# Values' PSUM banks and weight transfers in another order, and the exchanged queries copied by GpSimd

## The chip, the core and the metric

The kernel runs on one core of a Trainium2 chip. Its engines are TensorE (PE: matmuls), VectorE (DVE), ScalarE (ACT), GpSimd (POOL) and SP, which here only issues transfers (DMAs) between DRAM and the on-chip memory, SBUF. Matmuls write to PSUM, eight banks of 128 x 512 fp32. Each engine works through its own list of instructions in order, and engines wait for one another through semaphores. The metric is the device time of one execution in microseconds (us).

## The reference, cut to what matters

Two layers run over 1024 latent tokens (a grid of 16 x 64) and 256 context tokens of width 1024. Layer 0 is grouped-query attention, layer 1 neighbourhood attention; the change touches layer 1 alone. Its core is:

```python
q, k, v, g = jnp.split(h @ w_in, [NA_WIDTH, 2 * NA_WIDTH, 3 * NA_WIDTH], axis=-1)   # 16 heads of 64
s_loc = jnp.einsum('bqhd,biqjhd->bhqij', q_r, k_win) * scale + bias                  # 8 x 16 keys about each query
s_ctx = jnp.einsum('bqhd,bchd->bhqc', q_r, k_c) * scale                              # 256 context keys
p = jax.nn.softmax(jnp.concatenate([s_loc, s_ctx], axis=-1), axis=-1)
o = einsum(p_loc, v_win) + einsum(p_ctx, v_c)
y = (o * jax.nn.silu(g)) @ w_out
x = rms_norm(x + gate * y, final_g)
```

## The kernel before, in words

Every fp32 matrix is split into a high part (rounded to the matmul's fp32r type) and a low part (the rest), and a product is three matmuls: high by high, high by low, low by high.

**Second projections** (`out_and_second_projections`, from line 1209). Twelve pairs of 128-column blocks of `w_in` are computed, four each of queries (q), gates (g) and keys (k), in the order q g q g q g q g k k k k. Each pair from the third on takes seven products of a Strassen-like scheme; VectorE adds them up from PSUM (`add16`, `add11`, `add22`, `add12`, `add21`, lines 1961 to 1993), ScalarE and VectorE write the high and low parts into one of three staging slots, and SP stores them in DRAM (`store`, line 1441). A head pair's queries are stored in `kq` twice: once with the high part of each head on the first 64 partitions and the low part on the last 64, and once with the two halves exchanged, so that two matmuls of 128 rows give the whole product. `ITEM_DMAS` (line 1191) holds the number of stores of an item, from which the waits for a free staging slot are counted.

**Values.** Then 40 blocks of values (v) follow: four groups of 256 columns (i), ten tiles of tokens each (t), 24 matmuls of 256 columns a block (lines 1682 to 1703). Block u writes to the bank `V_RING[u % 6]`. The first six blocks wait for the last readers of their banks: 6 and 7 held the last pair's context keys, 0, 1, 2 and 3 its products. Later blocks wait until VectorE has read the block six before (`vout`). After block 2 eight transposes turn the second layer's gate row. ScalarE copies each block's high part to one of three staging slots (line 1864), VectorE its low part (line 2081), and SP stores it; block u waits for the store of block u - 3. The weights of the four groups are transferred by `v_weights(i)` (line 1429), cast by ScalarE (`v_high`, line 1807: the next group's after block 3 of a group) and their low part is made by VectorE (`v_low`, line 2018: after block 5).

**The order on SP** is written out by hand. At the end of the last key pair: the first stores of the pair, `v_weights(0)` ahead of them, then `restore()` (two halves of the activations come back from DRAM; needed by block 6), the rest of the pair's stores, `v_weights(1)`, `v_weights(2)`, and in the values' loop the store of each block, `v_weights(3)` after block 10, the eight pieces of the last layer's output weights after blocks 1, 3, ... 15 (`last_weights`, which GpSimd scales and splits, lines 2133 to 2139), and after block 30 `first_inputs`: keys, first queries and bias of the next stage, when GpSimd has scaled all eight pieces.

**Neighbourhood stage** (`neighbourhood_and_out`, line 2148). 32 units (four column strips s, eight head pairs i) of four steps. Unit u uses slot u % 2 of a key and query buffer. For each unit SP loads keys and queries (`kq_in`, line 2240, which waits until the scores of unit u - 2 are done), two bias tables, values and the gate. In step p TensorE computes the scores (line 2282), turns the probabilities of step p - 2 (line 2294) and multiplies by values; from step 36 on the output projection follows beside. VectorE takes the maximum and the low parts, ScalarE the exponentials and the high parts. GpSimd's loop is over groups of two steps: it multiplies the inverse sums by the gate (line 2553) and the result by them (line 2558), and once a unit splits the result into high and low (lines 2566 and 2568). The next unit's transfers and these steps run one or two units ahead of the output projection.

Of the kernel before, what the change touches and what calls it, by code (L numbers as in the profile page):

```python
# [1189 lines left out]

ITEM_DMAS = [{"q": 8, "k": 4, "g": 1}[kind] for kind, _ in PAIRS2 for _ in range(4 if kind == "k" else 2)]

# [11 lines left out]
def keys_before(j):  # L1204

    return sum(kind == "k" for kind, _ in PAIRS2[:j])


def out_and_second_projections(c, io, consts, mod, qk, hi, lo, wa, w1, keys, bias0, w_out, w, w_out1):
# [58 lines left out]
    with c.scope():  # L1268
# [87 lines left out]
        VB = D // 256  # L1356
        V_RING = (6, 7, 0, 1, 2, 3)

# [25 lines left out]
        with c.block() as block:  # L1384
            @block.sync
            def _(sp):
# [54 lines left out]
                def store(j, i, f=None):  # L1441
# [12 lines left out]
                    for low in range(2):  # L1454
                        for a in range(2):
                            rows, other = slice(64 * low, 64 * low + 64), slice(64 * (1 - low), 64 * (1 - low) + 64)
                            from_ = stage[64 * a:64 * a + 64, PLACE[slot], low * NLAT:low * NLAT + NLAT].bitcast(F32)
                            at = 2 * STRIP_KEYS + 256 * a if kind == "q" else STRIP_KEYS * a + 256 * f
                            from_ = from_.rearrange("p (s n) -> p s n", s=STRIPS)
                            sp.dma_start(io["kq"][m, :, rows, at:at + 256].rearrange("s p n -> p s n"), from_).then_inc(stored[slot], 16)  # L1460
                            if kind == "q":
                                sp.dma_start(io["kq"][m, :, other, at + 512:at + 768].rearrange("s p n -> p s n"),
                                             from_).then_inc(stored[slot], 16)

# [53 lines left out]
                for j in range(NP2):  # L1518
                    if j:
                        rest_of(j - 1)  # L1520
                    if j + 2 < NP2:
                        weights(j + 2)
                    if j < DIRECT:
                        store(j, 0)
                    if j == NP2 - 1:
                        v_weights(0)
                    if PAIRS2[j][0] == "k":
                        store(j, 0, 0)
                        store_ctx(j, 0)
                restore()  # L1530
                rest_of(NP2 - 1)
                v_weights(1)
                v_weights(2)

                def first_inputs():
# [5 lines left out]
                                 io["kc"].rearrange("i p a n -> p i a n")).then_inc(early, 16)  # L1541
                    sp.dma_start(keys[:, NH * NCTX:NH * NCTX + KQ].bitcast(F32), io["kq"][0, 0]).then_inc(early, 16)
                    sp.dma_start(bias0[:, :, NCTX:], io["bias_table"][0, KIND[0]]).then_inc(early, 16)

                for u in range(VB * TT):
                    v_store(u)
                    if u == TT:
                        v_weights(3)
                    if u == 3 * TT:
                        first_inputs()  # L1550
                    if u % 2 == 1 and u // 2 < KT:
                        last_weights(u // 2)
                for i in range(3):
                    sp.wait_ge(vst[i], v_stored_by(VB * TT + (i - VB * TT) % 3))
                sp.wait_ge(early, 48)

            @block.tensor
            def _(pe):
# [123 lines left out]
                for i in range(VB):  # L1682
                    _, vwhi, vwlo = v_buffers(i)
                    pe.wait_ge(vl, i + 1)
                    for t in range(TT):
                        u = i * TT + t
                        if u >= len(V_RING):
                            pe.wait_ge(vout, u - len(V_RING) + 1)
                        elif V_RING[u] in (6, 7):
                            pe.wait_ge(ctl, 2 * keys_before(NP2) - 1 + u)  # L1690
                        elif V_RING[u] == 0:
                            pe.wait_ge(c12, NP2 - DIRECT)
                        if u == CT + 4:
# [450 lines left out]

KQ = 2 * STRIP_KEYS + 4 * 256


def neighbourhood_and_out(c, io, consts, keys, bias0, w_hi, w_lo):
# [17 lines left out]
    with c.scope():  # L2166
        S, TB = c.ps("nS", [P, 2, 512]), c.ps("nTB", [P, 2, 512])
        O, acc = c.ps("nO", [P, 2, 512]), c.ps("nacc", [P, 2, 512])
        gl, zero = c.sem("gain_in"), c.sem("bias_zeroed")
        qkl, vl = [c.sem(f"qk_in{i}") for i in range(2)], [c.sem(f"v_in{i}") for i in range(2)]  # L2170
# [60 lines left out]
        with c.block() as block:  # L2231
            @block.sync
            def _(sp):
# [6 lines left out]
                def kq_in(u):  # L2240
                    s, i, slot = u // PAIRS, u % PAIRS, u % 2
                    if u >= 2:
                        sp.wait_ge(qkd, 4 * (u - 2) + 4)
                    sp.dma_start(kq[:, slot, :].bitcast(F32), io["kq"][i, s]).then_inc(qkl[slot], 16)

# [26 lines left out]
            def _(pe):  # L2272
                def scores(p):
                    s, i, a, f, slot = place(p)
                    if p % 4 == 0 and p:
                        pe.wait_ge(qkl[slot], 16 * (p // 8 + 1))
                    if p:
                        pe.wait_ge(mxd, p)
# [245 lines left out]
            def _(pool):  # L2524
# [3 lines left out]
                def root(tile):  # L2528
# [4 lines left out]
                    for n in range(3):  # L2533
# [8 lines left out]
                        pool.tensor_tensor(y, y, t, ALU.mult).then_inc(rootd if n == 2 else rcd, 1)  # L2542

                for gr in range(STEPS // 2):
                    s, i, a, _, slot = place(2 * gr)
                    if gr >= 24 and gr % 8 == 0:
                        root(gr // 8 - 3)
# [23 lines left out]
def backbone(nc, io, stop=None):  # L2571
    with ExitStack() as stack:
# [13 lines left out]
        io["gd"] = scratch("gate_scratch", [KT, P, T])  # L2586
        io["kq"] = scratch("kq_scratch", [PAIRS, STRIPS, P, 2 * STRIP_KEYS + 4 * 256])
        io["kc"] = scratch("k_ctx_scratch", [PAIRS, P, 2, NCTX])
# [74 lines left out]
```

## Time and profile before

| what | value |
|---|---|
| median of three runs | 1593.0 us (1592.8 to 1593.66) |
| profiled execution, its time | 1590.65 us |
| profiled execution, its span (first to last instruction) | 1588.9 us |
| granted TensorE clock, mean over the span | 0.987 |
| second projections, values, neighbourhood stage (from, to) | about 833 to 1092, 1095 to 1220, 1225 to 1589 us |

All rows below come from the profiled execution; their times count from the start of its span. A row of a timeline gives the start of an instruction (or of several alike, "x4"), how long it took, engine, line, operation, what it writes and reads, and in brackets how long its engine had been without work before it and what released it. "PEclk" is the clock granted to TensorE as a share of full speed; 1.00 is 2.4 GHz and 0.50 is 1.2 GHz. Busy spans of matmuls overlap, since matmuls are pipelined; the distance between starts is what one costs.

### The profile page before, as it was taken

Reading aid. Unit: us, or ns where it says so; the run is one execution under the profiler, and the core shown is the slowest. Engines: PE = TensorE matmul, PEld = TensorE weight load, DVE = VectorE, ACT = ScalarE, POOL = GpSimd, SP = SyncE. Lnnn points to the kernel's source line nnn. Section 1 sums busy time; section 2 is a strip of 40 time slices with the busy share of each in tenths; the row PEclk is TensorE's granted clock in tenths of the full one; section 3 lists DMA queues with packets and bytes.
Section 4 is the critical chain, followed back from the end, with each engine's and each line's share of the span. In section 5 each row is a group of like instructions: output and inputs, shape, how many; then the busy total and the mean of one; then the engine's idle time right before and its main releaser. Section 6 shows DMA issues by size and latency. Waiting matters only on the chain. (4 is left out here: it accounts for less than half of the span.)

```text
span 1588.9 us, 26222 instructions
## 1 busy us (share of the span) xinstructions
PE 1529.0 (96%) x9584; PEld 1327.2 (84%) x9584; DVE 923.5 (58%) x2024; ACT 812.3 (51%) x1860; POOL 395.5 (25%) x445
## 2 busy tenths in 40 slices
PE   6899999999999999989999999999898999999998
PEld 4677778898899989978888888888898889999996
DVE  4622212115888888864438966574221887787773
ACT  5322121215777777755554343343211887777773
POOL 1111100001222211110012333230560343444442
PEclk9999999999999999999999999999999999999999
DMA  9455521326310055015225576677946999999982
GB/s 361 147 168 172 178 63 46 117 77 192 94 23 13 17 176 177 18 49 155 80 90 156 158 219 197 194 212 229 290 118 213 309 309 288 289 287 283 276 261 67
DMA packets 204195, 268.74 MB, mean 169 GB/s; under 512 B 33458, under 2 KB 166148, under 8 KB 199940
## 3 DMA queue, kind: packets, MB, share of 16 engines
q1 hardware_dynamic: 201620, 258.68, 53.4%
q10 hardware_dynamic: 2448, 8.39, 1.8%
q8 instruction: 77, 1.26, 0.3%
q14 instruction: 50, 0.41, 0.1%
HBM read 195.72 MB, written 87.15 MB: 178 GB/s over the span
## 5 line engine op out<-in xcount | busy, mean ns | idle before, releaser
L496 PE MATMUL pp<-h_hi,w_hi 128*128 128x512 f32 (+1 forms) x408 | 147.9, 363 | 0.6 <-DVE w_lo L645 0.6
L1067 ACT ACTIVATE prob<-S,nm,qk_inv 128x512 f32<-128x512 f32 (+1 forms) x208 | 146.3, 707 | 3.5 <-DVE nm L1003 3.5
L2445 DVE CUSTOM_DVE_ANT_0 nprob<-nS,bias_set 128x640 f32<-128x640 f32 x128 | 105.1, 821 | 69.6 <-PE nS L2283 47.8
L498 PE MATMUL pp<-h_hi,w_lo 128*128 128x512 f32 (+1 forms) x408 | 144.6, 354 | 0.0
L497 PE MATMUL pp<-h_lo,w_hi 128*128 128x512 f32 (+1 forms) x408 | 144.4, 354 | 0.0
L2364 ACT CAST npt_hi<-nTB 128x256 fp32r<-128x256 f32 (+1 forms) x256 | 103.4, 426 | 58.8 <-PE nTB L2294 55.1
L1021 DVE TENSOR_TENSOR ptlo<-TB,pthi 128x512 fp32r<-128x512 f32 (+1 forms) x192 | 114.7, 597 | 29.8 <-ACT pthi L1079 27.9
L1079 ACT CAST pthi<-TB 128x512 fp32r<-128x512 f32 (+1 forms) x192 | 99.3, 517 | 63.1 <-PE TB L948 62.7
L996 DVE TENSOR_REDUCE mx<-S 128x1 f32<-128x512 f32 (+1 forms) x208 | 116.6, 580 | 10.7 <-PE S L940 9.3
L2458 DVE TENSOR_TENSOR npt_lo<-nTB,npt_hi 128x256 fp32r<-128x256 f32 (+1 forms) x256 | 115.1, 482 | 2.7 <-ACT npt_hi L2364 1.4
L565 ACT CAST w_hi<-w_raw 128x1024 fp32r<-128x1024 f32 x16 | 16.8, 1048 | 194.4 <-PE pp L498 165.1
L2355 ACT ACTIVATE nprob<-nprob,selector 128x640 f32<-128x640 f32 x128 | 106.6, 833 | 10.2 <-DVE selector L2445 9.4
L948 PE MATMUL TB<-ident,prob 128*128 128x128 f32 x672 | 108.6, 274 | 1.8 <-ACT prob L1067 0.8
L1608 PE MATMUL p<-h_hi,w_hi 128*128 128x512 f32 (+1 forms) x288 | 105.5, 366 | 1.3 <-POOL w_lo L2100 1.3
L1609 PE MATMUL p<-h_lo,w_hi 128*128 128x512 f32 (+1 forms) x288 | 105.3, 366 | 0.0
L1610 PE MATMUL p<-h_hi,w_lo 128*128 128x512 f32 (+1 forms) x288 | 105.3, 366 | 0.0
L2319 PE MATMUL nO<-npt_hi,v_strip 128*128 128x256 f32 (+1 forms) x384 | 102.6, 298 | 1.9 <-DMA gate_in<-gate_scratch 1.9
L1698 PE MATMUL p<-wv_hi,h_hi 128*128 128x256 f32 x320 | 93.0, 291 | 7.6 <-DVE k_ctx_stage L2016 3.4
L496 PEld LDWEIGHTS pp<-h_hi,w_hi 128*128 128x128 f32 x408 | 77.1, 189 | 26.1 <-issue 15.1
L2294 PE MATMUL nTB<-ident,nprob 128*128 128x128 f32 x640 | 96.6, 278 | 1.5 <-DVE npt_lo L2458 0.6
L970 PE MATMUL O<-pthi,v_hi 128*128 128x256 f32 x320 | 95.2, 298 | 0.0
L1699 PE MATMUL p<-wv_lo,h_hi 128*128 128x256 f32 x320 | 92.4, 289 | 0.0
(310 smaller groups left out, 4427.6 us busy)
## 6 DMA issues: line engine op xcount, KB each, us to landing
kq_scratch<-p_stage SPq DMA_DIRECT2D x128, 256.0 KB, 4.1
keys<-kq_scratch SPq DMA_DIRECT2D x32, 1024.0 KB, 5.8
bias_set<-bias_scratch SPq DMA_DIRECT2D x64, 384.0 KB, 6.9
wside<-in_mod_w SPq DMA_DIRECT2D x17, 1024.0 KB, 5.0
v_strip<-v_scratch SPq DMA_DIRECT2D x128, 128.0 KB, 5.7
bias_scratch<-bias_wide_scratch SPq DMA_DIRECT2D x16, 768.0 KB, 10.8
w_raw<-in_na_w_in SPq DMA_DIRECT2D x11, 1024.0 KB, 7.3
w_raw<-in_ga_w_in SPq DMA_DIRECT2D x9, 1024.0 KB, 5.1
```

The lines of the kernel that those rows point to most:

```text
L496: pe.matmul(acc, whi[:, k, ws], hi[:, k, a:a + width], start=(k == 0), stop=False)
L497: pe.matmul(acc, whi[:, k, ws], lo[:, k, a:a + width], start=False, stop=False)
L498: last = pe.matmul(acc, wlo[:, k, ws], hi[:, k, a:a + width], start=False, stop=(k == KT - 1))
L948: last = pe.transpose(TB[:, no % 2, b * P:(b + 1) * P], prob[:, p % 5, a + b * P:a + (b + 1) * P], consts["ident"][:, :])
L996: dve.tensor_reduce(mx[:, p % 5, k:k + 1], S[:, score_bank(p, k), 0:n], AX, ALU.max).then_inc(mxd, 1)
L1021: dve.tensor_tensor(lo[:, blocks, :], TB[:, no % 2, 0:n].rearrange("p (b q) -> p b q", q=P), hi[:, blocks, :], ALU.subtract).then_inc(lod, 1)
L1067: act.activation(prob[:, p % 5, a:a + n], S[:, score_bank(p, k), 0:n], ACT.Exp, bias=nm[:, p % 5:p % 5 + 1], scale=q_scale(h - 1, p) if p ...
L1608: pe.matmul(to, h, mov[0], start=begin, stop=False)
L1609: pe.matmul(to, h, mov[1], start=False, stop=False)
L1610: return pe.matmul(to, l, mov[0], start=False, stop=end)
L2355: act.activation(pr, pr, ACT.Exp, scale=-1.0, bias=nm[:, p % 4:p % 4 + 1], accum_out=sums[:, p % 8:p % 8 + 1]).then_inc(expd, 1)
L2458: dve.tensor_tensor(ptlo[:, p // 2 % 2, to, :], TB[:, k, 0:n * P].rearrange("p (b q) -> p b q", q=P), pthi[:, p // 2 % 2, to, :], ALU.subt ...
```

## The change

Three edits. The values' banks are used in the order 2, 0, 1, 6, 3, 7, each with the wait that frees it. The values' weights and the pieces of the last weights are issued at other places of SP's order: `v_weights(1)` before `restore()`, `v_weights(2)` after the store of block 6, the pieces of the last weights after blocks 7, 9, ... 21. And the exchanged copy of the queries is no longer stored in DRAM: a unit's transfer brings 1536 columns a partition and not 2048, and GpSimd copies each half of the partitions to the other half, a unit ahead (`swap`); the scores wait for it. The first unit's exchanged copy is brought by two transfers of 64 partitions in `first_inputs`.

```diff
-ITEM_DMAS = [{"q": 8, "k": 4, "g": 1}[kind] for kind, _ in PAIRS2 for _ in range(4 if kind == "k" else 2)]
+ITEM_DMAS = [{"q": 4, "k": 4, "g": 1}[kind] for kind, _ in PAIRS2 for _ in range(4 if kind == "k" else 2)]
...
-        V_RING = (6, 7, 0, 1, 2, 3)
+        V_RING = (2, 0, 1, 6, 3, 7)
...
-                            if kind == "q":
-                                sp.dma_start(io["kq"][m, :, other, at + 512:at + 768].rearrange("s p n -> p s n"),
-                                             from_).then_inc(stored[slot], 16)
...
+                v_weights(1)
                 restore()
                 rest_of(NP2 - 1)
-                v_weights(1)
-                v_weights(2)
...
-                    sp.dma_start(keys[:, NH * NCTX:NH * NCTX + KQ].bitcast(F32), io["kq"][0, 0]).then_inc(early, 16)
+                    sp.dma_start(keys[:, NH * NCTX:NH * NCTX + KQ_IN].bitcast(F32), io["kq"][0, 0]).then_inc(early, 16)
+                    for x in range(2):
+                        sp.dma_start(keys[64 * x:64 * x + 64, NH * NCTX + KQ_IN:NH * NCTX + KQ].bitcast(F32),
+                                     io["kq"][0, 0, 64 - 64 * x:128 - 64 * x, 2 * STRIP_KEYS:]).then_inc(early, 16)
...
                 for u in range(VB * TT):
                     v_store(u)
+                    if u == 6:
+                        v_weights(2)
                     if u == TT:
                         v_weights(3)
                     if u == 3 * TT:
                         first_inputs()
-                    if u % 2 == 1 and u // 2 < KT:
-                        last_weights(u // 2)
+                    if u >= 7 and u % 2 == 1 and u // 2 - 3 < KT:
+                        last_weights(u // 2 - 3)
...
                         elif V_RING[u] in (6, 7):
-                            pe.wait_ge(ctl, 2 * keys_before(NP2) - 1 + u)
-                        elif V_RING[u] == 0:
-                            pe.wait_ge(c12, NP2 - DIRECT)
+                            pe.wait_ge(ctl, 2 * keys_before(NP2) - 7 + V_RING[u])
+                        else:
+                            pe.wait_ge({2: p16d, 0: c11, 1: c22, 3: c12}[V_RING[u]], NP2 - DIRECT)
...
+KQ_IN = 2 * STRIP_KEYS + 2 * 256
...
-                    sp.dma_start(kq[:, slot, :].bitcast(F32), io["kq"][i, s]).then_inc(qkl[slot], 16)
+                    sp.dma_start(kq[:, slot, 0:KQ_IN].bitcast(F32), io["kq"][i, s]).then_inc(qkl[slot], 16)
...
                     if p % 4 == 0 and p:
                         pe.wait_ge(qkl[slot], 16 * (p // 8 + 1))
+                        pe.wait_ge(turnd, 2 * (p // 4))
...
+                def swap(u):
+                    if u >= UNITS:
+                        return
+                    slot = u % 2
+                    pool.wait_ge(qkl[slot], 16 * (u // 2 + 1))
+                    for x in range(2):
+                        pool.tensor_copy(kq[64 * x:64 * x + 64, slot, KQ_IN:],
+                                         kq[64 - 64 * x:128 - 64 * x, slot, 2 * STRIP_KEYS:KQ_IN]).then_inc(turnd, 1)
+                        pool.wait_ge(turnd, 2 * (u - 1) + x + 1)
+
+                pool.wait_ge(zero, SETS - 1)
+                swap(1)
                 for gr in range(STEPS // 2):
                     s, i, a, _, slot = place(2 * gr)
+                    if a == 0:
+                        if gr:
+                            pool.wait_ge(old, gr // 2)
+                        swap(gr // 2 + 2)
```

## Rows read from the trace of the kernel before

**Rows 1.** Page, part 1: engine, busy us (share of the span), instructions.

```profile
PE 1529.0 (96%) x9584; PEld 1327.2 (84%) x9584; DVE 923.5 (58%) x2024; ACT 812.3 (51%) x1860; POOL 395.5 (25%) x445
```

**Rows 2.** Windows, second projections: busy us (instructions) by engine, clock, DMA share, GB/s.

```profile
840.00:1080.00 240.00, 240.00 (x1137) 201.86 (x1136) 176.42 (x274) 98.06 (x187) 70.94 (x51) 1.00 0.64 188
```

**Rows 3.** Waits of TensorE from 1080 us on: line, releaser, total us, times, longest.

```profile
PE p L1698 <- DVE k_ctx_stage L2016: 3.4, 1, 3.4
...
PE nO L2319 <- DMA gate_in<-gate_scratch: 1.9, 3, 1.1
```

**Rows 4.** Timeline of TensorE in the values: start, us, line, form, [idle, releaser].

```profile
1095.15 0.56 PE L1698 MATMUL p<-wv_hi,h_hi 128*128 128x256 f32 x1 [3.35 <-DVE k_ctx_stage L2016]
...
1101.05 0.40 PE L1698 MATMUL p<-wv_hi,h_hi 128*128 128x256 f32 x1
...
1126.53 0.39 PE L1698 MATMUL p<-wv_hi,h_hi 128*128 128x256 f32 x1 [1.66 <-DVE v_stage L2081]
...
1132.23 0.58 PE L1698 MATMUL p<-wv_hi,h_hi 128*128 128x256 f32 x1 [2.56 <-DVE wv_lo L2021]
...
1135.17 0.41 PE L1699 MATMUL p<-wv_lo,h_hi 128*128 128x256 f32 x1
```

**Rows 5.** Windows, the values and the first strip; columns as in rows 2.

```profile
1095.00:1098.00 3.00, 2.85 (x13) 2.88 (x14) 1.94 (x6) 0.00 (x0) 0.00 (x0) 0.50 0.26 66
...
1101.40:1110.00 8.60, 8.60 (x75) 8.60 (x74) 1.79 (x5) 1.76 (x3) 0.00 (x0) 1.00 1.04 344
...
1125.00:1127.00 2.00, 0.47 (x4) 0.47 (x5) 0.42 (x1) 1.36 (x2) 0.00 (x0) 1.00 0.83 315
...
1250.00:1300.00 50.00, 48.58 (x370) 43.31 (x370) 43.67 (x126) 45.13 (x115) 23.45 (x35) 1.00 1.04 317
```

**Rows 6.** Timeline of VectorE in the values.

```profile
1090.44 2.29 DVE L2021 TENSOR_TENSOR wv_lo<-w_raw,wv_hi 128x2048 fp32r<-128x2048 f32 x1 [4.28 <-ACT wv_hi L1813]
...
1099.36 0.42 DVE L2016 TENSOR_TENSOR k_ctx_stage<-p,k_ctx_stage 128x256 fp32r<-128x256 f32 x1 [2.42 <-ACT k_ctx_stage L1805]
...
1129.01 3.16 DVE L2021 TENSOR_TENSOR wv_lo<-wv_raw,wv_hi 128x2048 fp32r<-128x2048 f32 x1
```

**Rows 7.** Timeline of ScalarE in the values.

```profile
1125.64 0.37 ACT L1864 CAST v_stage<-p 128x256 fp32r<-128x256 f32 x1 [16.99 <-DMA v_ctx_scratch<-v_stage]
```

**Rows 8.** Timeline of SP's transfer issues before the first value stores.

```profile
1114.20 1.82 SPq L1438 DMA_DIRECT2D wv_raw<-in_na_w_in  x2
1116.06 3.59 SPq L1477 DMA_DIRECT2D v_ctx_scratch<-v_stage  x2
```

**Rows 9.** GpSimd's forms: durations min/median/max; then one pass in its timeline.

```profile
L2566 POOL CAST on_hi<-n_o x32: 396/397/399, 1249.9 to 1562.0; 128x256 fp32r<-128x256 f32 x32
...
L2137 POOL CAST w_last_hi<-w_last_raw x8: 1036/1037/2982, 1130.1 to 1175.6; 128x1024 fp32r<-128x1024 f32 x8
...
1141.41 2.40 POOL L2135 TENSOR_TENSOR w_last_raw<-w_last_raw,gate_row 128x1024 f32<-128x1024 f32 x1
```

**Rows 10.** Timelines of SP, GpSimd and TensorE in the neighbourhood stage.

```profile
1243.59 0.32 SPq L2244 DMA_DIRECT2D keys<-kq_scratch  x1
...
1250.42 0.74 POOL L2568 TENSOR_TENSOR on_lo<-n_o,on_hi 128x256 fp32r<-128x256 f32 x1
...
1252.08 0.32 SPq L2244 DMA_DIRECT2D keys<-kq_scratch  x1
...
1253.07 0.35 PE L2282 MATMUL nS<-keys 128*128 128x256 f32 x1
...
1253.38 0.73 POOL L2558 TENSOR_TENSOR n_o<-silu_pad,n_inv 64x256 f32<-64x256 f32 x1 [1.26 <-issue]
...
1324.01 0.73 POOL L2568 TENSOR_TENSOR on_lo<-n_o,on_hi 128x256 fp32r<-128x256 f32 x1
...
1328.31 0.28 PE L2282 MATMUL nS<-keys 128*128 128x256 f32 x1
```

**Rows 11.** Line 2244, the key transfers: us from issue to landing.

```profile
DMA to landing us min/median/max: 4.6/5.7/10.4
```

More of the change, by code:

```diff
@@ L1455, in store @@
                         for a in range(2):
-                            rows, other = slice(64 * low, 64 * low + 64), slice(64 * (1 - low), 64 * (1 - low) + 64)
+                            rows = slice(64 * low, 64 * low + 64)
                             from_ = stage[64 * a:64 * a + 64, PLACE[slot], low * NLAT:low * NLAT + NLAT].bitcast(F32)
@@ L1550, in _ @@
                         first_inputs()
-                    if u % 2 == 1 and u // 2 < KT:
-                        last_weights(u // 2)
+                    if u >= 7 and u % 2 == 1 and u // 2 - 3 < KT:
+                        last_weights(u // 2 - 3)
                 for i in range(3):
                     sp.wait_ge(vst[i], v_stored_by(VB * TT + (i - VB * TT) % 3))
-                sp.wait_ge(early, 48)
+                sp.wait_ge(early, 80)
             @block.tensor
@@ L2168, in neighbourhood_and_out @@
         O, acc = c.ps("nO", [P, 2, 512]), c.ps("nacc", [P, 2, 512])
+        turnd = c.sem("q_swapped")
         gl, zero = c.sem("gain_in"), c.sem("bias_zeroed")
@@ L2586, in backbone @@
         io["gd"] = scratch("gate_scratch", [KT, P, T])
-        io["kq"] = scratch("kq_scratch", [PAIRS, STRIPS, P, 2 * STRIP_KEYS + 4 * 256])
+        io["kq"] = scratch("kq_scratch", [PAIRS, STRIPS, P, KQ_IN])
         io["kc"] = scratch("k_ctx_scratch", [PAIRS, P, 2, NCTX])
```

## The prediction

> **What bounds the kernel now.** I read the engines' shares first: TensorE is busy 96% of the span [rows 1], so a change can only save what TensorE waits, or runs at the low clock. While the second projections run, TensorE is busy for 240.00 of 240.00 us [rows 2]; the query stores lie there, so halving them can save nothing directly. From the values to the end, TensorE's waits are the next view [rows 3]: 3.4 us for the context keys' lower half, and 1.9 us for transfers early in the neighbourhood stage. Third, TensorE in order of time [rows 4]. The first value block starts at 1095.15 after 3.35 us without work, so the products had ended at 1091.80. It starts at half clock: granted 0.50 [rows 5], the 1.2 GHz level, up to about 1101.2. There 13 matmuls fill 2.85 us, 0.214 us each with some of the last one's tail, against 75 in 8.60 at 1.00 [rows 5], 0.115 (some of these are narrower; the neighbouring rows give 0.12). The slow stretch of 1095.15 to 1101.3 holds 29 matmuls; at 0.12 they take 3.5 us instead of 6.1: 2.7 us lost beside the wait. Later block 9 waits 1.66 us to 1126.53 at full clock, and block 10 waits 2.56 us to 1132.23 and then runs 15 matmuls slowly, to 1135.4: 1.4 us more. In the first strip of the neighbourhood stage the DMA engines are full (share 1.04, 317 GB/s) [rows 5].
>
> **The start of the values.** The old first bank waits for the context keys (their transfer, then two copies). The new first banks 2, 0 and 1 hold results whose readers finish before or during the wait, and bank 6 becomes the fourth block. What is late next is the first weights' lower half on VectorE: 1090.44 + 2.29 = 1092.73 [rows 6]. So TensorE starts at about 1092.8, a wait of 1.0 instead of 3.35: 2.4 us gained. A wait of 1.66 left the clock at 1.00 [rows 4, 5], so I take no slow stretch: 2.7 us more. TensorE is then 5.1 us ahead. Bank 7 is free when the second context pair is split, at 1099.8 [rows 6], bank 3 sooner; at 2.9 us a block they are reached after 1104.
>
> **What takes some of it back.** There are three staging slots, so block 3's copy on ScalarE waits until block 0's store has landed. That copy ran at 1125.64 [rows 7]; the store was issued at 1116.06 [rows 8], behind the restored halves, the last key stores and two 1 MB weight transfers at 1114.20. Of the weights the change moves one ahead of the restored halves (still ahead of the store) and the other behind block 6's store; the first two 512 KB pieces of the last weights go behind block 7. So 1 MB less lies ahead: at 344 GB/s [rows 5] 3.0 us, the low end. The high end: SP comes to the store 0.9 us sooner and it lands as the transfers with no weights ahead do, some 4 to 5 us instead of 9.6, which is 5.5 us. I take 4.0: block 3's copy at 1121.6. VectorE's part and the release took 0.9 (1125.64 to 1126.53), so block 9 starts at 1122.5; TensorE comes to it at 1124.87 - 5.1 = 1119.8 and waits 2.7 us. Thus about half of the head start is lost here.
>
> Block 10 needs the second weights' lower half. From block 3's copy to its end went 1132.17 - 1125.64 = 6.53 us, of which VectorE's subtraction took 3.16, beside GpSimd's first work on the last weights; the same operation alone took 2.29 [rows 6]. The last weights now come after block 7, so 6.53 - 0.87 = 5.66, and block 10 starts at 1127.3 instead of 1132.23: **4.9 us** gained. The two waits together (2.7, then 1.9) are like those of before (1.66, then 2.56), so I take the same slow stretch, 1.4 us, and no difference; between none (+1.4) and one of 29 matmuls (-1.3) lies the range of this term.
>
> Costed at nothing: the restored halves, now behind one more 1 MB, land at most 3 us later and are needed by block 6 at 1111, which has the slack up to block 9's wait. The third weights land some 10 us after block 6's store, near 1140, and are needed at 1156. GpSimd starts on the last weights some 10 us later, near 1137; its work of 8 x (2.40 + 1.04 + 2.40) = 47 us [rows 9] then ends near 1185, before SP asks for it at block 30 (1127.3 + 1.4 + 21 x 2.88 = 1189). Without that cover the first keys would land late, but nine blocks, 26 us, follow before the stage ends. Issue time on SP shrinks by 32 stores, one transfer is split into three.
>
> **GpSimd's copy.** Per unit two copies of 64 x 512, no row of which exists. By GpSimd's casts, 0.397 us for 256 columns and 1.037 for 1024 [rows 9], one takes 0.61, plus 0.08 between: 1.4 us for a pair with its last signal. 31 pairs are 43 us of an engine busy 25%. What matters is the path: keys landed, copies, then TensorE's scores. GpSimd comes free for unit 3 when unit 0's lower half is done, at 1250.42 + 0.74 = 1251.16; the scores start at 1253.07 [rows 10]: 1.91 us for the pair, and so for the 7 units 3 to 9 of the first strip. For unit 11 it is 1328.31 - 1324.74 = 3.57, and about so for the 22 later units. The keys, issued at 1243.59 [rows 10], have until 1251.7 for that, 8.1 us; the median lands in 5.7, the longest takes 10.4 [rows 11], and a quarter of the bytes goes. So a pair of 1.4 us hides, with 0.5 us to spare. Behind it on GpSimd waits the gate product of the next group, whose follower found GpSimd idle for 1.26 us [rows 10]: the pair shifts it by 1.4, which reaches the next by 0.1. Bounds: below nothing, 0; above, a two-input pass of 1024 columns takes 2.40 us [rows 9], so 1.3 us a copy, 2.7 a pair and 0.8 x 7 = 6 us of stalls. I take 0, since a copy is nearest to a cast.
>
> GpSimd's pass is its own case in the Trainium skill (GPSIMD Engine Reference, section 5.1): in ordinary element-wise work each core handles its own 16 partitions. A copy from one half of the partitions to the other does not fit that; no run here shows it. By that the pair would cost as in the slower rival.
>
> **The smaller key transfers.** A unit moves 2688 KB before and 2432 KB after. At 8.5 us a unit (key transfers issued at 1243.59 and 1252.08 [rows 10]) that is 324 GB/s, what the full engines moved (317), against 293 afterwards. So the late transfers that TensorE waited for (1.9 us, 3 times) should come in time: **1.9 us** gained; 0 if other transfers set them, 2.5 if the neighbouring gaps go too.
>
> **The sum.** 4.9 + 1.9 = 6.8 us. The profiled execution took 1590.65 us with a span of 1588.9; it lies 2.35 under the median of the three runs, 1593.0, whose spread is 0.9. From the profiled time that gives 1583.9, on the runs' median 1586.2, which I forecast as the time that is comparable.
>
> **Rivals.** *The head start is given back* (16%): block 0's store lands no sooner, because the stores of keys and not the weights hold the queue. Then block 10 moves only by the 0.9 us of the undisturbed subtraction, and the keys give 0 to 1.9: 1590 to 1592. For it speaks that some 2 MB of key stores lie ahead either way; against it, that the store was issued right behind two weight transfers and took 9.6 us.
>
> *The copy stalls TensorE, slower* (8%): the pair outlasts its window. A copy above 0.9 us begins to cost in the first strip, at 1.4 it has eaten the gain, and at 1.75 the other 22 units stall too. The price is GpSimd's slowest cast, 2.98 us [rows 9]: a pair 6.1, so 4.2 x 7 + 2.5 x 22 = 84 us, about 1670; at 2.0 us a copy (2.3 x 7 + 0.7 x 22 = 31 us, less 6.8) 1617. Against it: 32 casts of the last stage all took 0.396 to 0.399 beside a busy VectorE.
>
> *No clock loss at all* (14%): the store lands 5.5 us sooner or more, block 9's wait shrinks under 1.7 and the clock stays up. 1.5 + 1.4 more, about 1583.
>
> **How the numbers follow.** The forecast case has 62% and its own range is 1584 to 1588.5 (terms: store -1 to +1.5, clock -1.3 to +1.4, keys -1.9 to +0.6). The 80% range is 1582.5 to 1590.5: it takes in the better case and half of the given-back one. About 0.2%, 3.2 us, is what a measurement tells from no change. Faster by that needs under 1589.8: 62 + 14 + 2 = 78%; within it 13%; slower 9%, the stalls and a little more.
>
> **What would show it.** Right: the first value block at about 1.0 us after the last product at 1.00 clock, block 9's wait 2 to 3 us, block 10 some 5 us earlier; VectorE's second weights near 2.3 us; copies of 0.6 us and no wait of the scores for GpSimd; no wait for the gate transfer. Wrong: a wait of the scores for GpSimd's copy, a copy near 1 us or above, a slow stretch at the first block, or block 9 waiting up to the old time.

## The result, and the profile after

The changed kernel takes 1582.2 us, the median of five runs (1580.62 to 1582.54), against 1593.0 of the kernel before (1591.91 to 1596.68): a ratio of 0.9928, 95% interval 0.9914 to 0.9942, or 10.8 us. The forecast was 1586.2 with a range from 1582.5; the direction was right, the gain 4 us larger, and the range missed it by 0.3 us. Its profiled execution took 1582.35 us; that of before had 1590.65, so one pair of profiles shows only 8.3.

The page of the changed kernel, its first lines (because of the edits, lines of the second layer are numbered one to four higher than before in what follows, seven to ten higher in e10):

```profile
span 1580.5 us, 26316 instructions
...
PE 1525.3 (97%) x9584; PEld 1323.0 (84%) x9584; DVE 926.1 (59%) x2024; ACT 811.8 (51%) x1860; POOL 432.9 (27%) x507
```

TensorE's waits from the values on (line, releaser, total us, times, longest), to set beside [rows 3]:

```profile
PE p L1699 <- DVE wv_lo L2022: 1.8, 2, 1.5
PE p L1699 <- DVE v_stage L2082: 1.4, 1, 1.4
PE nTB L2298 <- DVE npt_lo L2462: 0.8, 5, 0.2
```

The wait for the context keys is gone, and so is that for the gate transfer. TensorE in order of time, as [rows 4], the starts of the first, tenth and eleventh value block (0, 9 and 10):

```profile
1092.07 0.39 PE L1699 MATMUL p<-wv_hi,h_hi 128*128 128x256 f32 x1 [0.37 <-DVE wv_lo L2022]
...
1120.50 0.39 PE L1699 MATMUL p<-wv_hi,h_hi 128*128 128x256 f32 x1 [1.38 <-DVE v_stage L2082]
...
1125.10 0.39 PE L1699 MATMUL p<-wv_hi,h_hi 128*128 128x256 f32 x1 [1.47 <-DVE wv_lo L2022]
```

Windows over these waits, behind them and over 50 us of the first strip, columns as in [rows 2]:

```profile
1091.70:1101.00 9.30, 8.93 (x74) 8.93 (x75) 6.08 (x17) 3.47 (x11) 0.00 (x0) 1.00 0.42 121
...
1118.00:1120.50 2.50, 1.12 (x11) 0.91 (x9) 0.42 (x1) 0.89 (x2) 0.00 (x0) 1.00 0.85 284
1122.00:1125.10 3.10, 1.63 (x15) 1.43 (x13) 3.01 (x4) 0.70 (x3) 0.00 (x0) 1.00 0.60 144
1125.10:1128.00 2.90, 2.90 (x24) 2.90 (x25) 1.13 (x3) 0.74 (x2) 0.00 (x0) 1.00 0.79 189
1241.60:1291.60 50.00, 49.33 (x380) 44.29 (x379) 44.55 (x130) 46.13 (x119) 30.58 (x46) 1.00 1.01 297
```

The values start after 0.37 us at full clock, and both later waits, 1.38 and 1.47 us, leave the clock at 1.00. In the first strip the transfers run at 297 GB/s and not 317, still with a share of 1.01. VectorE's two splits of weights, block 3's copy on ScalarE, and SP's issues ahead of it, to set beside [rows 6 to 8]:

```profile
1089.72 2.29 DVE L2022 TENSOR_TENSOR wv_lo<-w_raw,wv_hi 128x2048 fp32r<-128x2048 f32 x1 [3.67 <-ACT wv_hi L1814]
...
1122.76 2.28 DVE L2022 TENSOR_TENSOR wv_lo<-wv_raw,wv_hi 128x2048 fp32r<-128x2048 f32 x1
```

```profile
1119.61 0.37 ACT L1865 CAST v_stage<-p 128x256 fp32r<-128x256 f32 x1 [16.72 <-DMA v_ctx_scratch<-v_stage]
```

```profile
1108.62 6.59 SPq L1460 DMA_DIRECT2D kq_scratch<-p_stage  x8
1115.26 2.05 SPq L1474 DMA_DIRECT2D v_ctx_scratch<-v_stage  x2
1117.35 9.29 SPq L1478 DMA_DIRECT2D v_scratch<-v_stage  x10
1126.68 0.59 SPq L1438 DMA_DIRECT2D wv_raw<-in_na_w_in  x1
```

Block 0's store is issued 0.80 us sooner (1115.26 for 1116.06) and block 3's copy, which waits for its landing, runs 6.03 us sooner (1119.61 for 1125.64): some 4.3 us after the issue in place of 9.6. GpSimd's copies, and the key transfers, as [rows 9] and [rows 11]:

```profile
L2555 POOL CAST keys<-keys x62: 606/608/613, 1224.5 to 1531.0; 64x512 fp32r<-64x512 f32 x62
```

```profile
DMA to landing us min/median/max: 3.9/4.6/9.6
```

A copy takes 0.608 us, and TensorE's waits name none of them.

### The profile page after: what moved, and what is told of

Read it like the earlier page. It is cut to its first block and busy times, and to the rows that moved or that the text cites. A ratio compares the mean times of both kernels' runs of the same rounds, so it can differ in the third digit from the quotient of the medians.

```text
span 1580.5 us, 26316 instructions
## 1 busy us (share of the span) xinstructions
PE 1525.3 (97%) x9584; PEld 1323.0 (84%) x9584; DVE 926.1 (59%) x2024; ACT 811.8 (51%) x1860; POOL 432.9 (27%) x507
## 5 line engine op out<-in xcount | busy, mean ns | idle before, releaser
L2324 PE MATMUL nO<-npt_lo,v_strip 128*128 128x256 f32 (+1 forms) x384 | 91.7, 279 | 0.0
## 6 DMA issues: line engine op xcount, KB each, us to landing
bias_scratch<-bias_wide_scratch SPq DMA_DIRECT2D x16, 768.0 KB, 10.8
```

What stands on the lines that cost most here:

```text
L2324: last = pe.matmul(to[:, at:at + width], stat, lo[:, 256 * j + at:256 * j + at + width], start=False, stop=final)
```

## The experiments

Times are medians of the runs. "Before" is the kernel before, run beside it on the same chip. "Values" is how much sooner than in the first profile of before (1224.63) the neighbourhood stage's first score starts, in the one profiled execution. "Unit 31" is the time from that score to the first score of the last unit, from the same profile; the second strip begins at unit 8.

| kernel | time | before | ratio, 95% interval | values, us sooner | unit 31 |
|---|---|---|---|---|---|
| before, first profile | 1593.0 | | | 0 | 317.3 |
| changed | 1582.2 | 1593.0 | 0.9928, 0.9914 to 0.9942 | 8.5 | 317.5 |
| e1 banks alone | 1591.45 | 1595.03 | 0.9990, 0.9974 to 1.0006 | 2.4 | 318.5 |
| e2 order of weights alone | 1588.23 | 1595.03 | 0.9953, 0.9938 to 0.9968 | 6.2 | 323.5 |
| e3 both | 1586.57 | 1595.03 | 0.9946, 0.9931 to 0.9962 | 9.3 | 321.3 |
| e4 copy alone | 1590.58 | 1595.03 | 0.9970, 0.9959 to 0.9981 | -0.2 | 317.4 |
| e5 changed, no copy | 1582.42 | 1593.61 | 0.9934, 0.9915 to 0.9953 | 8.6 | 316.8 |
| e6 changed, full transfers | 1590.73 | 1593.61 | 0.9988, 0.9972 to 1.0005 | 6.1 | 329.3 |
| e7 changed, copies twice | 1588.55 | 1594.56 | 0.9970, 0.9957 to 0.9984 | 8.5 | 323.2 |
| e8 changed, third weights early | 1589.42 | 1593.61 | 0.9970, 0.9955 to 0.9985 | 2.4 | 316.1 |
| e9 changed, last weights early | 1585.08 | 1594.56 | 0.9947, 0.9922 to 0.9973 | 3.0 | 317.3 |
| e10 changed, value stores first | 1578.77 | 1593.61 | 0.9925, 0.9900 to 0.9951 | 11.7 | 315.4 |
| changed, again | 1582.65 | 1594.03 | 0.9935, 0.9913 to 0.9958 | 7.7 | 320.7 |
| e10 again | 1580.69 | 1594.03 | 0.9922, 0.9899 to 0.9945 | 11.0 | 316.1 |
| e11 as e10, without the copy | 1583.42 | 1594.03 | 0.9939, 0.9920 to 0.9959 | 9.9 | 325.9 |
| before, second and third profile (one run each) | 1597.9, 1595.01 | 1594.56 | | 1.6, 2.0 | 326.2, 323.6 |

### The change in its parts

**e1**: the kernel before with the new `V_RING` and its waits alone.

```diff
-        V_RING = (6, 7, 0, 1, 2, 3)
+        V_RING = (2, 0, 1, 6, 3, 7)
...
+                            pe.wait_ge({2: p16d, 0: c11, 1: c22, 3: c12}[V_RING[u]], NP2 - DIRECT)
```

> The new bank order alone, on the kernel before. Theory A (the values are a chain: early start, then block 3's copy waits for block 0's store, which weights hold back): the first block starts near 1092.8 at full clock, but block 9 still waits until about 1126.5, now some 6 us, and block 10 starts near 1132 as before; the time is 1.5 us faster to 1.5 us slower than the kernel before. Rival B (the parts add up): 5 us faster, since the early start of 2.4 us and the 2.7 us of clock are kept.

TensorE's timeline of it, blocks 9 and 10:

```profile
1125.54 0.58 PE L1698 MATMUL p<-wv_hi,h_hi 128*128 128x256 f32 x1 [6.32 <-DVE v_stage L2081]
...
1131.21 0.39 PE L1698 MATMUL p<-wv_hi,h_hi 128*128 128x256 f32 x1 [1.26 <-DVE wv_lo L2021]
```

The head start ends at block 9, which waits 6.32 us for VectorE, and that behind block 0's store. Of the time 3.6 us of median is left, and the interval of the ratio contains 1: no difference is shown. Theory A had the mechanism; the 2.4 us by which the profile's next stage starts sooner lie a little above its 1.5.

**e2**: the kernel before with the weights' new places alone.

```diff
+                v_weights(1)
                 restore()
                 rest_of(NP2 - 1)
-                v_weights(1)
-                v_weights(2)
...
+                    if u == 6:
+                        v_weights(2)
```

(and the pieces of the last weights after blocks 7, 9, ... 21).

> The new order of the weight transfers alone, with the old banks. Theory A: the first block starts at 1095.15 at half clock as before, block 0's store lands near 1120, block 9 has no wait, and block 10 follows it at about 1127.8 at full clock: 5.9 us faster. Rival B: only the later part, 3 to 3.5 us faster.

Block 10 starts at 1127.51 without a wait, though the values began late and at half clock as before; block 3's copy, in the timeline of ScalarE:

```profile
1121.18 0.37 ACT L1865 CAST v_stage<-p 128x256 fp32r<-128x256 f32 x1 [12.61 <-DMA v_ctx_scratch<-v_stage]
```

The next stage starts 6.2 us sooner, where Theory A said 5.9. The later part, the transfers, is thus worth more than the start. The two parts, 2.4 and 6.2, add up to 8.6, next to the 8.5 of the changed kernel.

**e3**: both of these, without GpSimd's copy.

> Banks and weight order together, without GpSimd's copy. Theory A: block 10 starts at about 1125.1 as in the changed kernel, 8.5 us faster than the kernel before; the neighbourhood stage takes its old time. Theory C (the copy and the smaller transfers are worth nothing at the end): the time is that of the changed kernel, within 1 us. Rival D (they are worth the 2 us by which the medians move more than the profiles): 2 us or more slower than the changed kernel.

The values gain what they gain in the changed kernel or 0.8 us more. Its median is 8.5 us below the kernel before; the rest, to the 10.8 of the changed one, is missing, which leans to Rival D. But the medians come from different chips, and the intervals of the two ratios overlap, so e3 doesn't decide it.

**e4**: GpSimd's copy and the smaller transfers on the kernel before.

```diff
-                    sp.dma_start(kq[:, slot, :].bitcast(F32), io["kq"][i, s]).then_inc(qkl[slot], 16)
+                    sp.dma_start(kq[:, slot, 0:KQ_IN].bitcast(F32), io["kq"][i, s]).then_inc(qkl[slot], 16)
...
+                        swap(gr // 2 + 2)
```

> GpSimd's copy with the smaller transfers alone, banks and weight order as before. Theory C: within 1 us of the kernel before, with units 7 to 10 of the neighbourhood stage some 2 us ahead and this given back by unit 31. Rival D: 2 us or more faster, with the lead kept to the end.

Here both were wrong in part. Unit 31 comes at 317.4, no sooner than in the first profile of before, as Theory C said; yet the median is 4.5 us below the kernel before on the same chip (interval 3.0 to 6.5), as Rival D said. Both can hold only if the profile of before was a good execution in this stage.

### What the key transfers cost

**Before, again**: the unchanged kernel, profiled twice more.

> The kernel before once more, for a second profile. Theory J (with full key transfers the first strip's late transfers differ from one execution to the next, and the profile first shown had few): the values end within 1 us of the first profile, and unit 31 starts 318 to 324 us after the stage's first score instead of 317.3. Rival M (executions differ everywhere alike): the difference of the span is spread over all stages.

> A third profile of the kernel before. Theory J: the values end within 1 us of the first profile and unit 31 starts 318 to 324 us after the first score. Rival M: the difference of the span is spread over all stages.

The second profile, TensorE's timeline: the first score, a wait in unit 9, and the first score of unit 31:

```profile
1223.03 0.55 PE L2282 MATMUL nS<-keys 128*128 128x256 f32 x1 [4.37 <-PEq L126]
...
1313.47 0.36 PE L2319 MATMUL nO<-npt_hi,v_strip 128*128 128x256 f32 x1 [3.45 <-DMA gate_in<-gate_scratch]
...
1549.22 0.28 PE L2282 MATMUL nS<-keys 128*128 128x256 f32 x1
```

Unit 31 starts 326.2 us after the first score, a little above the expected range, and 323.6 in the third profile; in the first it was 317.3. The values end 1.6 and 2.0 us sooner, also a little more than was expected. Theory J holds in that most of the difference lies in one place, but that place isn't the first strip: units 8 and 9, the first of the second strip, take 5.2 and 5.8 us more than in the first profile, the eight units of the first strip 3.2 and 0.8.

The long wait is the same one in both: the product of unit 8 waits for that unit's values and gate (one count covers six transfers; the gate is the last of them), 3.45 us, and 3.42 in the third profile, against 1.06 in the first. It costs more than its length. The third profile, the product and the window behind it, columns as in [rows 2]:

```profile
1310.16 0.55 PE L2319 MATMUL nO<-npt_hi,v_strip 128*128 128x256 f32 x1 [3.42 <-DMA gate_in<-gate_scratch]
...
1310.10:1316.00 5.90, 5.84 (x24) 5.48 (x24) 1.77 (x5) 1.14 (x3) 0.40 (x1) 0.50 1.00 269
```

Behind this wait TensorE runs 5.9 us at half clock, which loses about 2.9 us more (an estimate: half of the stretch). In all eight profiles with full transfers the longest wait of the stage for transfers is the one for unit 8, 1.06 to 4.04 us.

**e5 and e6** part the copy from its benefit. In e5 the scores use the queries' plain half twice, which leaves the exchanged half out of the computation; in e6 the exchanged half is stored and loaded in full, and GpSimd copies the same values over it.

```diff
-                    q1, q2 = kq[:, slot, at:at + P], kq[:, slot, at + 512:at + 512 + P]
+                    q1, q2 = kq[:, slot, at:at + P], kq[:, slot, at:at + P]
```

(e5, with `swap` and the wait for `turnd` removed; below, e6's load.)

```diff
-                    sp.dma_start(kq[:, slot, 0:KQ_IN].bitcast(F32), io["kq"][i, s]).then_inc(qkl[slot], 16)
+                    sp.dma_start(kq[:, slot, :].bitcast(F32), io["kq"][i, s]).then_inc(qkl[slot], 16)
```

> The changed kernel without GpSimd's copy: the scores use the queries' plain half twice, so the exchanged half is left out of the computation. It shows the smaller transfers alone. Theory E (the transfers of the first strip are what the edit repairs, and the copy hides): TensorE waits for no gate transfer, unit 31 starts 315 to 317.5 us after the stage's first score, the time is that of the changed kernel to 2 us less. Rival F (the copy costs on the path): 3 us or more less than the changed kernel.

> The changed kernel with the exchanged queries stored and loaded in full as before, and GpSimd's copy made over them all the same (it writes the same values): the copy without its benefit. Theory E: the waits for gate transfers come back, 2 to 5 us in the first strip's last units, unit 31 starts 318 to 324 us after the first score, and the median is 2 to 5 us above the changed kernel. Rival G (the smaller transfers are worth nothing, the medians only drift): within 1 us of the changed kernel.

Without the copy the time stays at a ratio of 0.9934, and unit 31 at 316.8, 0.7 us sooner: Rival F falls, and the copy is hidden but for a small rest. (The gate transfers are waited for even here, 1.6 us in two waits, so "no wait" was too strong.) The rest shows in units 24 to 27, where no transfer is late. Their first and last boundary, the first score of units 24 and 28, in the changed kernel and then in e5:

```profile
1458.34 0.29 PE L2286 MATMUL nS<-keys 128*128 128x256 f32 x1
...
1501.24 0.28 PE L2286 MATMUL nS<-keys 128*128 128x256 f32 x1
```

```profile
1457.91 0.28 PE L2285 MATMUL nS<-keys 128*128 128x256 f32 x1
...
1500.63 0.28 PE L2285 MATMUL nS<-keys 128*128 128x256 f32 x1
```

That is 42.90 us with the copy and 42.72 without. The eight profiles with the copy (e7 aside) have 42.86 to 42.93 there, the eight without it 42.68 to 42.72, and e7, with two copies, 43.43. If every unit pays its quarter of the 0.2 us, the copy costs about 1.5 us in all (an estimate); by which path is not shown.

In e6, with the copy and full transfers, TensorE's waits:

```profile
PE nO L2323 <- DMA gate_in<-gate_scratch: 8.5, 6, 4.0
...
PE nS L2286 <- POOL keys L2555: 0.8, 1, 0.8
```

The late transfers are back with 8.5 us, and most of the gain is lost: the median lies 8.5 us above the changed kernel's (8.3 above e5's, on the same chip), more than the expected 2 to 5, with a ratio of 0.9988 against 0.9928. Rival G falls.

**e7**: each copy made twice.

```diff
-                    for x in range(2):
+                    for x in range(4):
+                        h = x // 2
```

(with `h` in place of `x` in the slices, and the counts of `turnd` doubled.)

> The changed kernel with each of GpSimd's copies made twice, so a unit's pair takes about 2.7 us instead of 1.4. Theory E (the pair has 1.9 us in the first strip and 3.3 to 3.6 later): the scores of units 3 to 9 wait for GpSimd 0.8 to 0.9 us each, 5 to 6.5 us in all, later units for nothing; 4 to 6.5 us slower than the changed kernel. Rival K (a wait of GpSimd is absorbed by the slack of the steps around it): under 2 us slower.

TensorE's timeline in the first strip, and its waits:

```profile
1245.49 0.36 PE L2286 MATMUL nS<-keys 128*128 128x256 f32 x1 [0.73 <-POOL keys L2556]
1254.66 0.36 PE L2286 MATMUL nS<-keys 128*128 128x256 f32 x1 [0.72 <-POOL keys L2556]
```

```profile
PE nS L2286 <- POOL keys L2556: 4.3, 6, 0.7
```

Waits of up to 0.73 us at the units of the first strip, 4.3 us in all, and none for GpSimd later: unit 31 comes 5.7 us later than with one copy, and the time, 6.35 us above the changed kernel's on another chip, is near the upper end of Theory E. The window of 1.9 us for the pair [rows 10] is where the forecast put it.

**Changed again, e10 again, e11**, on one chip; e11 is e10 below without the copy and with full transfers.

> The changed kernel once more, beside the next two on one chip. Theory E: unit 31 starts within 1 us of 317.4 us after the stage's first score, as in the first profile, and the median is 10 to 12 us below the kernel before. Rival M (every execution differs alike): unit 31 at 319 or later.

> The stores ahead as in the one before, with banks and weight order, but with the queries' exchanged copy stored and loaded in full, and no copy by GpSimd. Theory E (the smaller transfers remove waits that differ from execution to execution): unit 31 starts 318 to 327 us after the first score, the median is 2 to 6 us above that of the kernel with the copy. Rival G: within 1 us.

The changed kernel's first strip varies too: here unit 31 comes at 320.7, where I had expected 317.4, and this is in its waits:

```profile
PE nO L2323 <- DMA gate_in<-gate_scratch: 2.1, 3, 1.3
```

e11's median is 2.7 us above e10's. In all, eight profiles with full transfers have unit 31 at 317.3 to 329.3, and the eight others, e7 aside, at 315.4 to 320.7. A profile is one execution of a stage that varies this much, so the price is read from medians: 2.7 us (e11 against e10), 4.5 us (e4), and 8.5 us in e6, where the copy also waits for the larger key transfer. The sign is shown by e4 and e6, and e11's medians agree; the size is known no closer.

### What holds back block 0's store

**e8**: the changed kernel with `v_weights(2)` again behind `rest_of`, ahead of the value stores.

```diff
                 rest_of(NP2 - 1)
+                v_weights(2)
...
-                    if u == 6:
-                        v_weights(2)
```

> The changed kernel with the third value weights issued again ahead of the value stores. Theory A: block 0's store is issued about 0.6 us later and lands 3 to 5.5 us later, near 1123 to 1125; block 9 waits 4.5 to 7 us and starts at half clock, block 10 starts near 1128.5 to 1130.5; 4 to 8 us slower than the changed kernel. Rival H (the key stores hold the queue, not the weights): within 1 us of the changed kernel.

SP's issues, block 3's copy, and block 9 on TensorE:

```profile
1114.98 0.86 SPq L1438 DMA_DIRECT2D wv_raw<-in_na_w_in  x1
1115.89 1.89 SPq L1474 DMA_DIRECT2D v_ctx_scratch<-v_stage  x2
```

```profile
1125.16 0.37 ACT L1864 CAST v_stage<-p 128x256 fp32r<-128x256 f32 x1 [22.68 <-DMA v_ctx_scratch<-v_stage]
```

```profile
1126.05 0.58 PE L1698 MATMUL p<-wv_hi,h_hi 128*128 128x256 f32 x1 [7.34 <-DVE v_stage L2081]
```

The store is issued 0.63 us later than in the changed kernel, as expected, and the copy comes 5.55 us later. Block 9 waits 7.34 us and starts at half clock; 6.2 of the 8.5 us are lost. The stores of blocks 0 and 1 (KB, median us from issue to landing) in the kernel before, in the changed kernel and in e8:

```profile
v_ctx_scratch<-v_stage SPq DMA_DIRECT2D x2, 256.0 KB, 8.8
```

```profile
v_ctx_scratch<-v_stage SPq DMA_DIRECT2D x2, 256.0 KB, 4.0
```

```profile
v_ctx_scratch<-v_stage SPq DMA_DIRECT2D x2, 256.0 KB, 8.9
```

One 1 MB transfer issued just ahead of these stores costs them 4.9 us on the way, and the kernel before, with two of them there, was no slower. So the sum of the bytes ahead doesn't tell the price; weights directly ahead hold the queue, and Rival H falls.

**e9**: the changed kernel with the pieces of the last weights after blocks 1, 3, ... 15.

```diff
-                    if u >= 7 and u % 2 == 1 and u // 2 - 3 < KT:
-                        last_weights(u // 2 - 3)
+                    if u % 2 == 1 and u // 2 < KT:
+                        last_weights(u // 2)
```

> The changed kernel with the pieces of the last weights issued after blocks 1, 3, ... 15 again. Theory A: GpSimd starts near 1125 and works beside VectorE's split of the second weights, which takes 2.5 to 3.2 us instead of 2.28; the stores of blocks 2 to 5 come up to 1 us later; block 10 starts 0.5 to 2 us later, the time is 0.5 to 2 us above the changed kernel. Rival L: no difference.

GpSimd and VectorE in order of time, then blocks 9 and 10:

```profile
1126.93 2.98 POOL L2138 CAST w_last_hi<-w_last_raw 128x1024 fp32r<-128x1024 f32 x1
```

```profile
1126.07 2.94 DVE L2022 TENSOR_TENSOR wv_lo<-wv_raw,wv_hi 128x2048 fp32r<-128x2048 f32 x1
```

```profile
1121.81 0.39 PE L1699 MATMUL p<-wv_hi,h_hi 128*128 128x256 f32 x1 [2.04 <-DVE v_stage L2082]
...
1129.07 0.39 PE L1699 MATMUL p<-wv_hi,h_hi 128*128 128x256 f32 x1 [2.62 <-DVE wv_lo L2022]
```

Windows around these two blocks, columns as in [rows 2]:

```profile
1124.00:1127.00 3.00, 2.45 (x12) 2.25 (x11) 1.27 (x2) 0.75 (x2) 2.44 (x2) 0.63 0.92 242
1129.00:1132.00 3.00, 2.93 (x15) 2.93 (x16) 0.39 (x3) 0.37 (x1) 2.92 (x2) 0.60 0.84 270
```

The split takes 2.94 us beside GpSimd, and a GpSimd cast 2.98 beside it, as in [rows 6, 9]. Block 10 starts 4.0 us later than in the changed kernel, and after each of the two waits, of 2.04 and 2.62 us, TensorE soon runs a stretch at half clock (granted 0.63 and 0.60 in the windows); the next stage starts 5.5 us later, of which the second stretch makes 1.5. My expectation had the order of causes and left out the clock. Before, it fell behind the second wait only (1.00 behind 1.66 us, 0.50 behind 2.56); behind the changed kernel's waits (1.38 and 1.47) it did not. The length of one wait doesn't decide it: in e4 block 9 came after 2.67 us without work and ran on at 1.00:

```profile
1126.67:1129.80 3.13, 3.13 (x24) 2.93 (x24) 1.41 (x3) 1.94 (x3) 2.04 (x1) 1.00 0.67 138
```

The median of e9, 1585.08, lies 2.9 us above the changed kernel's, on another chip, and the intervals of the two ratios overlap; what is shown is the profile's 5.5 us.

**e10**: the changed kernel with the first three blocks' stores ahead of the last context and key stores.

```diff
                 restore()
-                rest_of(NP2 - 1)
+                store(NP2 - 1, 1, 1)
+                for u in range(3):
+                    v_store(u)
+                store_ctx(NP2 - 1, 1)
+                store(NP2 - 1, 0, 1)
+                store(NP2 - 1, 1, 0)
```

> The changed kernel with the first three blocks' stores issued ahead of the last context and key stores. Theory A: block 0's store is issued near 1103 and lands near 1110, blocks 9 and 10 wait for nothing, block 10 starts at about 1121.7 instead of 1125.1: 3 to 3.5 us faster than the changed kernel. Rival I (what was held back moves on: the second weights or the restored halves come late instead): block 6 or block 10 waits, less than 1 us faster.

> The first three blocks' stores ahead of the last key stores, once more. Theory A: no wait in blocks 9 and 10, the next stage starts 3 us sooner than in the changed kernel, and the median is 3 to 4 us below it on the same chip. Rival I: less than 1 us below it.

The first value stores on SP, block 3's copy, and the only wait of the values:

```profile
1103.29 2.05 SPq L1474 DMA_DIRECT2D v_ctx_scratch<-v_stage  x2
```

```profile
1112.31 0.37 ACT L1871 CAST v_stage<-p 128x256 fp32r<-128x256 f32 x1 [9.23 <-DMA v_ctx_scratch<-v_stage]
```

```profile
PE p L1705 <- DVE wv_lo L2028: 0.3, 1, 0.3
```

Issued at 1103.29, the store lands by 1112.3, and blocks 9 and 10 wait for nothing; the next stage starts 3.2 us sooner than in the changed kernel. The medians are 1578.77, and 1580.69 on the second chip, where the changed kernel has 1582.65: 2.0 us less, between theory and rival. It is the fastest of the kernels tried, though the interval of its ratio overlaps that of the changed kernel. (One of its first runs took 1590.58, which the ratio in the table counts and the median passes over.)

## Why the prediction was wrong

**The start of the values** was right: a wait of 0.37 us (1.0 forecast, since the first weights' split ended 0.7 us sooner in this execution) and full clock.

**"I take 4.0: block 3's copy at 1121.6"** is the first step that failed. It came at 1119.61, 6.0 us sooner, beyond the high end of 5.5. Both ends were named, and I chose between them. The low end priced a weight transfer by its bytes, 3.0 us; e8 shows that one directly ahead of the store costs 5.5 us (0.6 of it because the store is issued later), as the high end had it. The other weight transfer, "still ahead of the store", had landed at 1102.4, 13 us before the store was issued.

**"So I take the same slow stretch, 1.4 us"** failed with it: the waits came to 1.38 and 1.47 in place of 2.7 and 1.9, and the granted clock stayed at 1.00. The two together make the values' gain 8.5 us for 4.9. This was the rival "No clock loss at all", given 14% and a time of about 1583. VectorE's split took 2.28 us, as forecast. Against the two later profiles of before, whose values end sooner, the gain is 6.5 to 6.9, and 5.7 to 6.1 with the changed kernel's second profile: above 4.9 in every pairing.

**The smaller key transfers, "1.9 us gained"**: the step that sized the term by one profile failed. Between the two first profiles the lead is 2.2 us at unit 10 and nothing at unit 31; between medians the edit is worth 2.7 to 8.5. The term counted TensorE's waits alone; where the wait for unit 8 is long, half clock follows it.

**"It lies 2.35 under the median"** is the same error in the sum. I carried that difference to the forecast as a constant. The two later profiles of before spend 6 to 9 us more in the neighbourhood stage than the first, mostly on the late transfers of unit 8 and the half clock behind them; the gap between profile and median was thus at least in part what the edit removes. In the first pair of profiles the total of 8.3 us is close to the sum of 6.8 partly by luck: the values gave 8.5, the transfers nothing. The measured 10.8, and 11.4 on another chip, lie within what the parts allow (5.7 to 8.5 and 2.7 to 8.5); a closer split is not shown.

**The copy** took what was worked out: 0.608 us for 0.61, and TensorE's waits name it only in the changed kernel's second profile (0.2 us in all), apart from e6 and e7. "I take 0" was a little low: 0.2 us per four units, about 1.5 in all by estimate, as under e5. For the slower rival the page on GpSimd (Trainium skill, GPSIMD Engine Reference, section 5.1) was the ground that element-wise work keeps to a core's own partitions; this copy from one half of the partitions to the other took 0.606 to 0.613 us in 62 cases, as a cast of its length by [rows 9] would, so the measurement decides against a price for the crossing. **The rival that gives back the head start** did not come: e1 has it, without the weights' order.

What stays open: why unit 8's transfers come late in one execution and not in another, and by which path a copy that no score waits for costs 0.2 us per four units. That price accounts for about half of the 1.8 us which the changed kernel's first profile loses to that of before from unit 12 to unit 31.

## What to carry to other kernels

A store that frees a buffer is worth more in the queue than a load that is needed later, so place each by when it is waited for. An early start helps only as far as the next ring, here three staging slots, reaches; look for that wait before counting the head start. And where a stage is bound by full transfer engines, take more than one profile of it before pricing a wait, since a difference between profile and median can be the very wait that the change removes.

## What the runs showed of the hardware

A weight transfer of 1 MB issued directly ahead of a 256 KB store made it land 5.5 us later (e8; 4.9 of it between issue and landing), though at 344 GB/s [rows 5] its bytes take 3.0; with two of them ahead, in the kernel before, the stores took no longer (8.8 us against 8.9, median of two). GpSimd's cast from one half of the partitions to the other took 0.608 us, and interpolation between its casts within them (0.397 for 256 columns, 1.037 for 1024) gives 0.61. Two waits of TensorE close together, 1.38 and 1.47 us, left the granted clock at 1.00; in e9, waits of 2.04 and 2.62 us were each followed by a stretch at half, but in e4 one of 2.67 us was not. A wait of 3.42 us in the neighbourhood stage was followed by 5.9 us at 0.50.
